# Last dilated head and the start of the mix stage: ScalarE's splits reordered, two chunks' gate blocks first

## The edit

On ScalarE, in the last head, the splits of stages 3, 4, 6 and 7 go behind other work of their stage (layer norm, exponentials and store); in stage 7 the order was split, exponentials, store, token copy `d_vtok(h, 0)`, layer norm, load, and becomes exponentials, store, layer norm, split, token copy, load. The mix stage begins with the gate blocks of chunks 0 and 1, then the pointwise and attention blocks of both; the pointwise block waits for each of its input chunks instead of for all eight. The second chunk's gates get buffers of their own (`ta_next`, `tc_next`), the last part of the turned probabilities goes to the bank `PV` instead of `A[3]`, and the weighing waits for all four copies. The exchange of statistics through memory stays.

```diff
+MIX_FIRST = ((0, 0), (0, 1), (1, 0), (1, 1), (0, 2), (0, 3), (1, 2), (1, 3))
...
+        turn_bank, LAST_TURNED = (*A[0:3], PV), (0, 1, 2, 3)
...
             if name == "mix":
+                if isinstance(i, int) and i < 2:
+                    i, b = MIX_FIRST[4 * i + b]
...
+            def d_stage(h, b):
+
+                last = h == JOINED - 1
+                if not last or b in (0, 1, 2, 5, 8):
+                    split("dil", 0, 9 * h + b)
+                if b == 8:
+                    d_vtok(h, 1)
+                    d_norm(h)
+                if last and b in (3, 5, 6, 8):
+                    layer_norm(b)
...
+                    if b == 3:
+                        if last:
+                            split("dil", 0, 9 * h + b)
+                        d_result(h - 1)
+                if b == 4:
+                    d_exp(h, 0)
+                    d_store(h, 0)
+                if last and b in (4, 6):
+                    split("dil", 0, 9 * h + b)
+                if b == 6:
+                    d_load(h, 1)
+                if b == 7:
+                    d_exp(h, 1)
+                    d_store(h, 1)
+                    if last:
+                        layer_norm(7)
+                        split("dil", 0, 9 * h + b)
+                    d_vtok(h, 0)
+                    d_load(h, 0)
...
-            for b in range(3):
-                split("mix", 0, b)
-                if b == 0:
-                    layer_norm(9)
-                    d_vtok(last, 2)
-                    for x in range(4):
-                        d_copy(last, x, x)
-                if b < 2:
-                    mix_tanh(0, b)
+            split("mix", 0, 0)
+            layer_norm(9)
+            d_vtok(last, 2)
+            for x in range(4):
+                d_copy(last, x, LAST_TURNED[x])
+            mix_tanh(0, 0)
+            split("mix", 0, 1)
+            mix_tanh(0, 1)
+            split("mix", 0, 2)
             d_result(last)
+            mix_tanh(1, 0)
             split("mix", 0, 3)
-            with act.Fori(1, KC) as i:
+            mix_tanh(1, 1)
+            split("mix", 1, 0)
+            split("mix", 1, 1)
+            mix_hi(0)
+            split("mix", 1, 2)
+            split("mix", 1, 3)
+            with act.Fori(2, KC) as i:
...
             h = JOINED - 1
-            for b in range(3):
-                if b == 2:
-
-                    pe.wait_ge(l_lo, KC)
-                products("mix", 0, b, b, (Ch, Cl, 0) if b == 2 else H)
-                if b == 0:
-                    d_values(h, 2)
-                    pe.wait_ge(l_normed, KC)
-                    for x in range(4):
-                        d_turn(h, x, x)
-                if b == 1:
-                    d_weigh_band(h)
-                    d_weigh_residues(h, 0)
-                    d_weigh_residues(h, 1)
-
+            products("mix", 0, 0, 0, H)
+            d_values(h, 2)
+            for x in range(4):
+                d_turn(h, x, LAST_TURNED[x])
+            products("mix", 0, 1, 1, H)
+            pe.wait_ge(d_out, 4 * h + 4)
+            d_weigh_band(h)
+            d_weigh_residues(h, 0)
+            d_weigh_residues(h, 1)
+            products("mix", 0, 2, 2, H)
+            products("mix", 0, 3, 3, H)
+            products("mix", 1, 0, 0, (Ch, Cl, 0), each=lambda c: pe.wait_ge(l_lo, c + 1))
             pe.wait_ge(d_lo, JOINED)
-            products("mix", 0, 3, 3, (Ah, Al, 0), chunks=JOINED)
-            with pe.Fori(1, KC) as i:
+            products("mix", 1, 1, 1, (Ah, Al, 0), chunks=JOINED)
+            products("mix", 1, 2, 2, (Ch, Cl, 0))
+            products("mix", 1, 3, 3, (Ah, Al, 0), chunks=JOINED)
+            with pe.Fori(2, KC) as i:
```

More of the change, by code:

```diff
@@ L229, in build @@
                 c_sq_sum = sb("c_sq_sum", [P, S], F32, dil)
+                sb("filler2", [P, S], F32, dil)
             ctanh = dq[0][:, :]
@@ L235, in build @@
                 mixed = sb("mixed", [P, S], F32, mix)
+                sb("filler3", [P, 3072 + 512], F32, mix)
+                ta_next, tc_next = (sb(f"t{x}_next", [P, S], F32, mix) for x in "ac")
         with ExitStack() as three:
@@ L528, in _ @@
                 pars = pairs(name)
-                with sp.Fori(0, TURNS[name] // pars) as h:
+                if name == "mix":
+                    for b in range(2 * PH[name].nb):
+                        load(name, b // 4, b % 4)
+                with sp.Fori(2 if name == "mix" else 0, TURNS[name] // pars) as h:
                     for par in range(pars):
@@ L600, in turns @@
                 pars = pairs(name)
-                with pool.Fori(0, TURNS[name] // pars) as h:
+                if name == "mix":
+                    for b in range(2 * PH[name].nb):
+                        split(name, b // 4, b % 4)
+                with pool.Fori(2 if name == "mix" else 0, TURNS[name] // pars) as h:
                     for par in range(pars):
@@ L1031, in d_copy @@
                 at, w = PART[x]
-                f(dST[:, at:at + w], A[bank][:, 0:w], ACT.Copy).then_inc(d_out, 1)
+                f(dST[:, at:at + w], turn_bank[bank][:, 0:w], ACT.Copy).then_inc(d_out, 1)
             def d_result(h):
@@ L1064, in layer_norm @@
                         f(Ch[:, c, :], C[:, c, :], ACT.Copy, scale=0.5).then_inc(l_hi, 1)
+            def d_stage(h, b):
[7 more added lines that the diff above has]
+                    layer_norm(b)
+                if h:
+                    if b == 0:
+                        d_vtok(h - 1, 2)
+                    if b == 1:
+                        for x in range(3):
+                            d_copy(h - 1, x, x)
+                    if b == 2:
+                        d_copy(h - 1, 3, 0)
+                    if b == 3:
[17 more added lines that the diff above has]
+                    d_load(h, 0)
@@ L1067, in _ @@
             for h in range(JOINED):
                 for b in range(9):
[L1069 to L1075, removed]
-                        if b == 0:
-                            d_vtok(h - 1, 2)
-                        if b == 1:
-                            for x in range(3):
-                                d_copy(h - 1, x, x)
-                        if b == 2:
-                            d_copy(h - 1, 3, 0)
-                        if b == 3:
-                            d_result(h - 1)
@@ L1085, in _ @@
[L1085 to L1096, removed]
+                    d_stage(h, b)
             def mix_tanh(i, b):
-                act.wait_ge(evac, PH["mix"].g(i, b) + 1)
+                first = isinstance(i, int) and i < 2
@@ L1101, in mix_tanh @@
+                act.wait_ge(evac, (PH["mix"].G + 2 * i + b if first else PH["mix"].g(i, b)) + 1)
                 base = V_HALFGATE + 8 * b
@@ L1103, in mix_tanh @@
                 apart(act, act_turn)
-                f((ta, tc)[b][:], mg[:], ACT.Tanh, scale=0.5, bias=col).then_inc(m_tanh, 1)
+                to = (ta_next, tc_next) if first and i == 1 else (ta, tc)
+                f(to[b][:], mg[:], ACT.Tanh, scale=0.5, bias=col).then_inc(m_tanh, 1)
             def mix_hi(i):
@@ L1773, in mix_lo @@
                 stt(ch(Gl, i), mixed[:], 0.5, ch(Gh, i).bitcast(F32), ALU.mult, ALU.subtract).then_inc(m_lo, 1)
[L1776 to L1787, removed]
+            for p in range(4):
+                if p:
+                    dve.wait_ge(m_tanh, p)
+                mix_gate(0, p)
+                if p < 2:
+                    layer_norm(9 + p)
+                if p == 2:
+                    d_result(last)
+                if p > 1:
+                    mix_norm(p - 2)
+            for i in range(2):
+                if i:
+                    mix_lo(0)
+                arrived("mix", 1, 2 * i)
+                stt(yc[:], (tc, tc_next)[i][:], 1.0, proj[PH["mix"].bank(2 * i, 1)][:], ALU.add, ALU.mult).then_inc(evac, 1)
+                arrived("mix", 1, 2 * i + 1)
+                stt(ya[:], (ta, ta_next)[i][:], 1.0, proj[PH["mix"].bank(2 * i + 1, 1)][:], ALU.add, ALU.mult).then_inc(evac, 1)
+                dve.wait_ge(evac, PH["mix"].g(1, 2 * i + 1) + 1)
+                tt(mixed[:], ya[:], yc[:], ALU.add).then_inc(m_mixed, 1)
+            with dve.Fori(2, KC) as i:
+                own.turns(2, KC, 1, i)
                 mix_gate(i, 0)
@@ L2301, in d_turn @@
                 for j in range(w // P):
-                    ins = pe.transpose(A[bank][:, j * P:(j + 1) * P], dS[:, at + j * P:at + (j + 1) * P], ident[:])
+                    ins = pe.transpose(turn_bank[bank][:, j * P:(j + 1) * P], dS[:, at + j * P:at + (j + 1) * P], ident[:])
                 ins.then_inc(d_turned, 1)
```

## The program it belongs to

```python
h = rms_norm(x, norm_mix_pre)
q, k, v, glu_in, gates = split(h @ w_in)
a = dilated_attention(q, k, v, rel_bias)       # 3 dilation groups joined into each of 4 heads of 128
y_a = a @ w_attn_out                           # 512 -> 1024
c = causal_depthwise_conv(c_val * sigmoid(c_gate), ...)
c = silu(layer_norm(c, conv_ln_g, conv_ln_b))
y_c = c @ conv_pw_w                            # 1024 -> 1024, "pointwise"
g_a, g_c = split(sigmoid(gates + b_gate))
mixed = g_a * y_a + g_c * y_c
out = mixed @ w_out
```

## The kernel as it stood

| | us |
|---|---|
| median of 3 runs | 1855.65 (1855.44 to 1856.48) |
| the profiled execution, its own time | 1857.1 |
| its span in the trace | 1855.1 |
| TensorE busy | 1825.0 (98%) |
| VectorE busy | 898.8 (48%) |
| ScalarE busy | 753.1 (41%) |
| GpSimd busy | 788.6 (43%) |
| mean granted TensorE clock | 0.995 |

### Profiler output for the unedited kernel

One profiled execution on the slowest core, in us unless ns is written; L12 is line 12 of the kernel. 1 busy time (PEld: TensorE's weight loads), 2 busy tenths in 40 slices (PEclk: granted clock), 3 DMA queues, 4 the chain that ended last, 5 costly groups with the idle time before them and its releaser, 6 DMA issues.

```text
span 1855.1 us, 23918 instructions
## 1 busy us (share of the span) xinstructions
PE 1825.0 (98%) x8508; PEld 1507.7 (81%) x8508; DVE 898.8 (48%) x1578; ACT 753.1 (41%) x1205; POOL 788.6 (43%) x376
## 2 busy tenths in 40 slices
PE   8999999999999999999999999997999899999998
PEld 6888888887888777887888888886888678888887
DVE  5246566443110565443259989955233454554202
ACT  5334443433334565533342243346233364444313
POOL 4443443444444333444444444353444354444442
PEclk9999999999999999999999999999999999999999
DMA  5333323333333332333333433321333323333332
GB/s 170 99 87 95 91 80 92 86 102 102 91 95 110 91 91 80 91 101 88 94 91 102 99 96 85 82 74 52 96 91 102 91 79 91 93 99 96 108 99 94
DMA packets 294608, 174.23 MB, mean 94 GB/s; under 512 B 16400, under 2 KB 282152, under 8 KB 294528
## 3 DMA queue, kind: packets, MB, share of 16 engines
q1 hardware_dynamic: 281408, 165.10, 31.2%
q0 software_dynamic: 2448, 7.93, 1.4%
q10 hardware_dynamic: 10672, 0.14, 0.3%
HBM read 170.95 MB, written 2.20 MB: 93 GB/s over the span
## 4 chain that ended last, share of the span: by engine, by line
PE 94%; ACT 2%; DMA 1%; DVE 1%; issue 0%; POOL 0%; SPq 0%; DVEq 0%; ACTq 0%; POOLq 0%
PE proj L1932 23%; PE proj L1934 23%; PE proj L1933 23%; PE A L2191 1%; PE A L2193 1%; PE A L2192 1%; PE A L2471 1%; PE A L2472 1%; PE A L2473 1%; PE PV L2071 1%; PE A L2036 1%; PE A L2046 1%; PE A L2129 1%; PE PV L2129 1%; DMA wraw<-w_in 1%; PE A L2121 1%
## 5 line engine op out<-in xcount | busy, mean ns | idle before, releaser
L552 POOL TENSOR_TENSOR wlo<-wraw,whi 128x1024 fp32r<-128x1024 f32 (+1 forms) x305 | 725.3, 2380 | 998.3 <-ACT whi L687 995.6
L687 ACT ACTIVATE whi<-wraw 128x1024 fp32r<-128x1024 f32 (+1 forms) x304 | 318.8, 1049 | 704.1 <-DMA wraw<-w_in 170.3
L1932 PE MATMUL proj<-Hh,whi 128*128 128x512 f32 x1448 | 576.9, 398 | 1.4 <-DVE Ol L1343 1.0
L1934 PE MATMUL proj<-Hh,wlo 128*128 128x512 f32 x1448 | 565.4, 390 | 0.0
L1933 PE MATMUL proj<-Hl,whi 128*128 128x512 f32 x1448 | 565.1, 390 | 0.0
L1932 PEld LDWEIGHTS proj<-Hh,whi 128*128 128x128 f32 x1448 | 272.7, 188 | 60.1 <-DVE Ol L1343 1.4
L1934 PEld LDWEIGHTS proj<-Hh,wlo 128*128 128x128 f32 x1448 | 272.5, 188 | 57.8
L1933 PEld LDWEIGHTS proj<-Hl,whi 128*128 128x128 f32 x1448 | 272.8, 188 | 57.1 <-issue 2.4
L1615 DVE SCALAR_TENSOR_TENSOR A<-cin,dwT,A 128x512 f32<-128x512 f32 x232 | 175.1, 755 | 6.8
L1932 PE MATMUL proj<-Oh,whi 128*128 128x512 f32 x256 | 101.2, 395 | 1.3 <-DVE Ol L1408 1.3
L1934 PE MATMUL proj<-Oh,wlo 128*128 128x512 f32 x256 | 99.7, 389 | 0.0
(11 more groups left out here) (464 smaller groups left out, 2899.4 us busy)
## 6 DMA issues: line engine op xcount, KB each, us to landing
wraw<-w_in SPq DMA_DIRECT2D x68, 512.0 KB, 3.8
wraw<-fox_w_in SPq DMA_DIRECT2D x57, 512.0 KB, 3.7
wraw<-ret_w_in SPq DMA_DIRECT2D x44, 512.0 KB, 3.8
wraw<-w_up SPq DMA_DIRECT2D x44, 512.0 KB, 3.8
wraw<-w_out SPq DMA_DIRECT2D x40, 512.0 KB, 3.9
wraw<-w_down SPq DMA_DIRECT2D x22, 512.0 KB, 3.6
wraw<-w_mem_kv SPq DMA_DIRECT2D x16, 512.0 KB, 4.0
wraw<-conv_pw_w SPq DMA_DIRECT2D x8, 512.0 KB, 3.8
```

The source lines that it names most:

```text
L552: pool.tensor_tensor(wlo[s][:, 0:r, :], wraw[s][:, 0:r, :], whi[s][:, 0:r, :].bitcast(F32), ALU.subtract).then_inc(w_lo, 1)
L687: f(whi[s][:, 0:r, :], wraw[s][:, 0:r, :], ACT.Copy).then_inc(w_hi, 1)
L1932: mm(dst, whi[s][:, c, :], xh, start=(first and c == 0), stop=False)
L1934: ins = mm(dst, wlo[s][:, c, :], xh, start=False, stop=(last and c == chunks - 1))
```

## Measured

The kernel needs nearly the same time, 0.19% less.

The changed kernel takes 1852.81 us (median of 17 runs, 1852.02 to 1853.85), the kernel before 1856.21 us (17 runs, 1854.89 to 1858.29). The ratio is 0.9981, with a 95% interval of 0.9973 to 0.9988: 3.4 us or 0.19% faster.

A forecast was written before the change was run, and what follows sets the result against it. TensorE was taken to bound the kernel, so only its standstills could change. Waits of 10.5 us for 9.9 and one 1.7 us dip for two gave about 1 us less, up to 2: 1854.2 us, range 1850.8 to 1857.4.

The forecast's parts named there:

- Two waits (3.5 us) and one dip go: Mix stage: later pointwise and attention blocks, pointwise input taken by chunk, remove TensorE's last two waits, 3.5 us, and a 1.7 us dip.
- The wait for the token copy grows from 4.3 to 8.0 us: Behind the last dilated products: layer norm part and one split, put ahead of ScalarE's copy, add 4.7 us less 1.0 us.
- the exponentials start 1.0 us earlier: ScalarE, last dilated head: a split leaves the exponentials' front, taking 1.0 us off the token copy's delay of 4.7 us.
- The wait for the scaled probabilities shrinks from 2.1 to 1.0 us: Behind the first gate block: exchange and normalisation end some 1.4 us later, but the block covers more, leaving about 1.0 us.
- A new wait of 1.5 us for all four copies: Before the weighing: copies of turned probabilities end at 1283.0 by estimate, the gate block before at about 1281.5, so 1.5 us.
- One dip of 1.7 us for two, 3.4 us in all: TensorE's clock in the touched stretch: two dips cost about 3.4 us together; one of 1.7 us stays.
- 10.5 us for 9.9: TensorE's waits in the touched stretch, summed: 10.5 us after the change against 9.9 us before.
- the band of no change: Whole kernel's time within 0.2% of the kernel before, given a chance of 0.68.

## Looking back

### Why the prediction was right or wrong

**The main cause of the measured 3.4 us** is that TensorE no longer stands still before the first pointwise block for low parts of the layer norm (`Cl`, the rest that rounding leaves) that it did not need yet (2.1 us), and that the clock dip that the trace shows behind this wait (a stretch at the lower clock, 1.7 us) went with it. With nothing changed but that this block waits for each chunk as it comes to it, in the old order of blocks, the kernel had a ratio of 0.9979 (0.9970 to 0.9988) to the kernel before; the full change has 0.9981 (0.9973 to 0.9988). In the full change the two gate blocks in front do the same work: the low parts are complete at 1285.9 and the pointwise block begins at 1295.6, so that its waits by chunk find everything there. How much of the gain is the dip is less sure than the wait: with ScalarE's new order alone the same wait of 2.1 us was there and no dip followed.

**The rest of the change nearly cancels.** The new mix order also ends the wait of 1.4 us for the attention's low parts, and pays 1.3 us for the four copies of turned probabilities. The wait for the token copy (ScalarE's copy of the first turned value block, for which TensorE stands still behind its last dilated block) grew by 2.9 us and the dip behind it by 0.6 us, and the wait of 2.1 us for the scaled probabilities went. With the 2.1 and 1.7 us above, this makes 2.5 us less. The other 0.9 us lies around the stops that went, a little at each: from the start of the weighing to the next block it took 3.6 us before, the wait for Cl not counted, and 3.4 us after; the turning of the probabilities took 1.8 us without the wait inside it, and 1.55 us after. ScalarE's new order alone gave no gain (ratio 1.0002, 0.9993 to 1.0011), and the mix part without it as much as the whole, within the intervals (0.9976, 0.9967 to 0.9985).

Point by point:

- *Two waits (3.5 us) and one dip go.* They did. The forecast laid this on the place of the blocks and the wait by chunk together. The run with the wait by chunk alone shows that for the low parts of the layer norm this is enough; that the place of the blocks would be enough too is read from the trace of the changed kernel, where these parts are there 9.7 us ahead.
- *The wait for the token copy grows from 4.3 to 8.0 us.* It grew to 7.2 us: the direction was right and the term 0.8 us too large. The forecast let the exponentials start 1.0 us earlier. Measured from the end of TensorE's last dilated block they start 1.8 us earlier, since ScalarE also waited less for the weight block of the last head's stage 5 (13.08 us before, 11.91 us after, as its two rows below show). With ScalarE's old order the wait for the token copy was 4.3, 4.9 and 5.6 us in three traces, so it varies by 1.3 us on its own.

```profile
1245.12 1.06 ACT L687 ACTIVATE whi<-wraw 128x1024 fp32r<-128x1024 f32 x1 [13.08 <-DMA wraw<-w_in]
```

```profile
1243.23 1.06 ACT L700 ACTIVATE whi<-wraw 128x1024 fp32r<-128x1024 f32 x1 [11.91 <-DMA wraw<-w_in]
```

- *The wait for the scaled probabilities shrinks from 2.1 to 1.0 us.* It vanished. The scaling ended 0.75 us later, counted from that block's end, not 1.4 us, and TensorE came to it 3.6 us later: 2.9 us by the longer wait for the token copy, 0.65 us by the slower gate block.
- *A new wait of 1.5 us for all four copies.* It was 1.3 us, and went when two copies released the weighing again. The two ends from which it was forecast, 1283.0 for the copies and 1281.5 for the gate block, were given without working; they were 1281.2 and 1280.0, both earlier, and only the difference came out.
- *One dip of 1.7 us for two, 3.4 us in all.* It was one of 2.1 us for 1.5 and 1.7 us. That the one left cost more is not the longer wait's doing as far as the traces show: behind the token copy's wait the dip cost 1.4 to 2.8 us in eight traces, 2.8 us behind a wait of 4.9 us and 1.5 us behind one of 7.2 us.

The step that missed is the sum of waits, "10.5 us for 9.9": it was 8.5 us, 1.4 us less instead of 0.6 us more. The dips together went down by 1.1 us instead of 1.7 us, and the 0.9 us around the stops was no term of the forecast. The forecast therefore had 1 to 2 us of gain where 3.4 us were measured. 1854.2 us were forecast and 1852.81 us measured, inside the range of 1850.8 to 1857.4 us. The gain of 0.19% lies at the very edge of the band of no change that was called the likeliest, and its interval (0.12 to 0.27%) reaches over it: on which side it fell is luck.

**Why the longer wait for the token copy cost little.** With this copy put back ahead of the layer norm part, its wait went from 7.2 to 2.8 us, and the kernel was not measurably faster than the full change. TensorE then waited 3.8 us for the scaled probabilities, because VectorE's operations on the exchanged statistics stood still while GpSimd worked on two weight blocks (2.5 and 2.1 us for pairs that take 0.24 us). In sum TensorE waited 1.9 us less, and behind the 3.8 us the clock fell a second time, which cost 2.5 us. With one of the two splits put behind the scaling as well, one long pair was left and the wait for the scaled probabilities fell to 1.9 us.

**Why the low parts were late.** The last pair of operations that makes them took 3.44 us in the kernel before, where the pairs ahead of it took 1.3 us, and GpSimd began on a weight block in its middle. So the wait of 2.1 us looks like the same stall; no run moved that block.

What stays open: how often a wait of 2.1 us is followed by a dip, and why the weight block of stage 5 lands so late, on which the start of the layer norm and so the token copy hang. No run took the store of the statistics away.

### What to carry to other kernels

Let a long accumulation wait for each operand as it comes to it. A wait for all of them at its head costs what the last one is late, here 2.1 us, and can cost a clock dip besides (1.7 us in one trace, none in another), although the data are needed microseconds later. And when a copy is moved ahead to release TensorE, follow the chain of the next operand: here VectorE's part of it came earlier and ran into GpSimd's weight blocks, the waits fell by 1.9 us in place of 4.4 us, and a second dip of 2.5 us took that too. Count the dips beside the waits.

### What the runs showed of the hardware

- A pair of VectorE's tensor-tensors on 128x8 float32 in SBUF took up to 2.46 us instead of 0.24 us while GpSimd worked on a 128x1024 block, and ended 0.1 us behind it. The Trainium skill (SBUF — State Buffer, section "Who interferes with whom") says that a VectorE instruction with two SBUF inputs contends with a GpSimd instruction that reads SBUF, and that the port pair they share is an exclusive lock. The traces agree: VectorE's pair ended at 1267.73, GpSimd's block at 1267.62.
- A wait of 2.1 us was followed by a granted clock of 0.72 (six-microsecond slice) in the kernel before and of 1.00 in the kernel with ScalarE's new order alone, in the same place.
- The dip behind TensorE's wait for the token copy cost 1.4 to 2.8 us in eight traces, in no order with the wait: 1.6 us behind 2.8 us, 2.8 us behind 4.9 us, 1.5 us behind 7.2 us.
- In every one of the traces ScalarE stood idle 11.9 to 14.6 us for a 512 KB weight block that was issued 1.0 to 2.5 us after the 4 KB store of statistics; the median from issue to landing of such blocks is 3.8 us. Whether the store is the reason was not tried.
